# Rotary stage of a hybrid encoder layer: inverse roots on ScalarE, the wide addition on GpSimd, three buffers for products

### Which function is being tuned?

```python
q = rms_norm(q.reshape(b, s, N_Q_HEADS, HEAD_DIM), q_norm)     # 8 heads of 64
k = rms_norm(k.reshape(b, s, N_KV_HEADS, HEAD_DIM), k_norm)    # 2 heads of 64
q = apply_axial_rope(q, tables)                                # x1*c - x2*s, x1*s + x2*c
k = apply_axial_rope(k, tables)
scale = 1.0 / math.sqrt(HEAD_DIM)
...
scores = jnp.einsum('bqhgd,bkhd->bhgqk', q_blk, k) * scale
p = jax.nn.softmax(scores, axis=-1)

def rms_norm(x, g):
    return x * lax.rsqrt(jnp.mean(x * x, axis=-1) + EPS) * g
```

### What does the change do?

The inverse roots of all ten heads are formed on ScalarE as exp(-0.5 ln(ss/64 + eps) - 0.5 ln 8). The factor 1/sqrt(8), once in the queries and once in the keys, gives the 1/8 of the scores. The addition of the 512 query columns goes from VectorE to GpSimd. The products have three buffers in place of two, the two copies of queries and keys on ScalarE become one, and the order of the steps on ScalarE, VectorE and GpSimd is another. TensorE's program is as before.

```diff
-        t1b = [aview(15 * KB + 512 + j * 2560, 2560, F32) for j in range(2)]
+        t1b = [aview(o, 2560, F32) for o in (15 * KB + 512, 18 * KB, 81 * KB)]
...
 # GpSimd
-                def head_root(T):
...
+                def add_halves(T):
                     n = s * NT + T
+                    pool.wait_ge(s_qc, 2 * n + 2)
+                    pool.wait_ge(s_qs, 2 * n + 2)
+                    pool.tensor_tensor(out=t1b[T % 3][:, 0:512], in0=t1b[T % 3][:, 0:512], in1=t2b[T % 2][:, 0:512],
+                                       op=ALU.add).then_inc(s_qadd, 1)
+
+                sin_mul(0)
                 for T in range(NT):
-                    sin_mul(T)
-                    head_root(T)
+                    if T + 1 < NT:
+                        sin_mul(T + 1)
+                    add_halves(T)
...
 # ScalarE
-                    act.activation(out=qkb[T % 3][:, 0:512], in_=bank(b0), func=AF.Copy).then_inc(s_qev, 1)
                     act.wait_ge(s_kvmm, n + 1)
-                    act.activation(out=qkb[T % 3][:, 512:640], in_=bank(b0 + 1, 128, 128), func=AF.Copy)
+                    act.activation(out=qkb[T % 3], in_=pp[T % 3][:, 0:640], func=AF.Copy).then_inc(s_qev, 1)
...
-                    if T >= 2:
-                        act.wait_ge(s_rot, n - 1)
-                    act.activation(out=t1b[T % 2], in_=qkb[T % 3], func=AF.Square).then_inc(s_qsq, 1)
+                    if T >= 3:
+                        act.wait_ge(s_rot, n - 2)
+                    act.activation(out=t1b[T % 3], in_=qkb[T % 3], func=AF.Square).then_inc(s_qsq, 1)
+
+                def inverse_roots(T):
+                    n = s * NT + T
+                    act.wait_ge(s_qss, n + 1)
+                    act.activation(out=ql[T % 2][:, 0:10], in_=qss[T % 2][:, 0:10], func=AF.Ln, scale=1.0 / 64,
+                                   bias=eps_t[:]).then_inc(s_qln, 1)
+                    act.wait_ge(s_qln, n + 1)
+                    act.activation(out=qr[:, T, :], in_=ql[T % 2][:, 0:10], func=AF.Exp, scale=-0.5,
+                                   bias=eighth[:]).then_inc(s_qr, 1)
...
                 copy(0)
                 square_heads(0)
                 copy(1)
+                square_heads(1)
+                inverse_roots(0)
                 for T in range(NT):
-                    if T + 1 < NT:
-                        square_heads(T + 1)
                     if T + 2 < NT:
                         copy(T + 2)
+                        square_heads(T + 2)
+                    if T + 1 < NT:
+                        inverse_roots(T + 1)
                     evac(T)
...
 # VectorE, finish(T)
-                    dve.tensor_tensor(out=t1[:, 0:512], in0=t1[:, 0:512], in1=t2[:, 0:512], op=ALU.add).then_inc(s_qadd, 1)
...
                 sums(0)
+                rotate(0)
+                sums(1)
                 for T in range(NT):
-                    rotate(T)
                     if T + 1 < NT:
-                        sums(T + 1)
+                        rotate(T + 1)
+                    if T + 2 < NT:
+                        sums(T + 2)
                     finish(T)
```

More of the change, by code:

```diff
@@ L107, in build_program @@
         qss = [sb("qss%d" % i, [128, 16], F32) for i in range(2)]
-        qv = [sb("qv%d" % i, [128, 16], F32) for i in range(2)]
-        qr = [sb("qr%d" % i, [128, 8], F32) for i in range(2)]
-        rk = sb("rk", [128, NT, 2], F32)
+        ql = [sb("ql%d" % i, [128, 16], F32) for i in range(2)]
+        qr = sb("qr", [128, NT, 10], F32)
+        eps_t = sb("eps_t", [128, 1], F32)
+        eighth = sb("eighth", [128, 1], F32)
         pp = [st.enter_context(nc.psum_tensor("pp%d" % i, [128, 1024], F32)) for i in range(4)]
@@ L213, in build_program @@
         s_qss = sem("q_ss_done")
-        s_qv = sem("q_var_done")
+        s_qln = sem("q_ln_done")
         s_qr = sem("q_rstd_done")
@@ L218, in build_program @@
         s_qadd = sem("q_add_done")
+        s_kadd = sem("k_add_done")
+        s_hconst = sem("head_const_done")
         s_rot = sem("rot_done")
@@ L349, in pool_program @@
             pool.memset(nhalf[:], -0.5).then_inc(s_nhalf, 1)
+            pool.memset(eps_t[:], EPS).then_inc(s_hconst, 1)
+            pool.memset(eighth[:], -0.5 * math.log(8.0)).then_inc(s_hconst, 1)
             pool.wait_ge(s_nhalf, 1)
@@ L390, in sin_mul @@
                     if T >= 2:
-                        pool.wait_ge(s_qadd, 3 * (n - 1))
+                        pool.wait_ge(s_qadd, n - 1)
+                        pool.wait_ge(s_kadd, n - 1)
                     for c0, heads, tab in ((0, 8, sin_q), (512, 2, sin_k)):
@@ L397, in sin_mul @@
                         pool.tensor_tensor(out=tdst, in0=qsrc, in1=sinb, op=ALU.mult).then_inc(s_qs, 1)
-                def head_root(T):
+                def add_halves(T):
                     n = s * NT + T
[L401 to L406, removed]
-                    if T >= 2:
[L408 to L412, removed]
+                    pool.wait_ge(s_qc, 2 * n + 2)
[3 more added lines that the diff above has]
+                sin_mul(0)
                 for T in range(NT):
-                    sin_mul(T)
-                    head_root(T)
+                    if T + 1 < NT:
+                        sin_mul(T + 1)
+                    add_halves(T)
                 pool.wait_ge(s_qc, (s + 1) * 2 * NT)
-                pool.wait_ge(s_qadd, (s + 1) * 3 * NT)
+                pool.wait_ge(s_rot, (s + 1) * NT)
                 pool.dma_start(out=wout_a, in_=wout_d[512:1024, :].rearrange("(c p) f -> p c f", p=128)).then_inc(s_wouta, 16)
@@ L816, in evac @@
                                    func=AF.Copy).then_inc(s_kTe, 1)
+                if s == 0:
+                    act.wait_ge(s_hconst, 2)
                 copy(0)
@@ L832, in attention @@
                 act.wait_ge(s_qc, (s + 1) * 2 * NT)
-                act.wait_ge(s_qadd, (s + 1) * 3 * NT)
+                act.wait_ge(s_qadd, (s + 1) * NT)
+                act.wait_ge(s_rot, (s + 1) * NT)
                 for i in range(256):
@@ L839, in attention @@
                     act.wait_ge(s_st, n0 + i + 1)
-                    act.activation(out=PT[i % 3][:], in_=pp[i % 2][:, :], func=AF.Exp, scale=rk[:, kc, kv:kv + 1]).then_inc(s_pt, 1)
+                    act.activation(out=PT[i % 3][:], in_=pp[i % 2][:, :], func=AF.Exp, scale=qr[:, kc, 8 + kv:9 + kv]).then_inc(s_pt, 1)
             for T in range(4):
@@ L981, in sums @@
                     if T >= 2:
-                        dve.wait_ge(s_qv, n - 1)
-                    dve.tensor_reduce(out=qss[T % 2][:, 0:8], in_=t1b[T % 2][:, 0:512].rearrange("p (f h d) -> p h f d", f=2, h=8),
+                        dve.wait_ge(s_qln, n - 1)
+                    dve.tensor_reduce(out=qss[T % 2][:, 0:8], in_=t1b[T % 3][:, 0:512].rearrange("p (f h d) -> p h f d", f=2, h=8),
                                       axis=AX.XY, op=ALU.add)
-                    dve.tensor_reduce(out=qss[T % 2][:, 8:10], in_=t1b[T % 2][:, 512:640].rearrange("p (f h d) -> p h f d", f=2, h=2),
+                    dve.tensor_reduce(out=qss[T % 2][:, 8:10], in_=t1b[T % 3][:, 512:640].rearrange("p (f h d) -> p h f d", f=2, h=2),
                                       axis=AX.XY, op=ALU.add).then_inc(s_qss, 1)
@@ L989, in rotate @@
                     n = s * NT + T
-                    t1, t2 = t1b[T % 2], t2b[T % 2]
                     dve.wait_ge(s_qss, n + 1)
@@ L994, in rotate @@
                         cosb = tab[:, T, :].rearrange("p (f d) -> p f d", f=2).unsqueeze(2).broadcast_to([128, 2, heads, 32])
-                        dve.tensor_tensor(out=t1[:, c0:c0 + w].rearrange("p (f h d) -> p f h d", f=2, h=heads),
+                        dve.tensor_tensor(out=t1b[T % 3][:, c0:c0 + w].rearrange("p (f h d) -> p f h d", f=2, h=heads),
                                           in0=qkb[T % 3][:, c0:c0 + w].rearrange("p (f h d) -> p f h d", f=2, h=heads),
@@ L1007, in finish @@
                     for dup in range(2):
[L1008 to L1012, removed]
+                        ins = dve.tensor_tensor(out=krot[T % 2][:, :, dup, :].rearrange("p h (f d) -> p f h d", f=2),
+                                      in0=t1b[T % 3][:, 512:640].rearrange("p (f h d) -> p f h d", f=2, h=2),
+                                      in1=t2b[T % 2][:, 512:640].rearrange("p (f h d) -> p f h d", f=2, h=2),
+                                      op=ALU.add)
+                    ins.then_inc(s_kadd, 1)
+                    dve.wait_ge(s_qadd, n + 1)
                     dve.wait_ge(s_qr, n + 1)
-                    rq_b = qr[T % 2][:].unsqueeze(1).unsqueeze(3).broadcast_to([128, 2, 8, 32])
+                    rq_b = qr[:, T, 0:8].unsqueeze(1).unsqueeze(3).broadcast_to([128, 2, 8, 32])
                     dve.tensor_tensor(out=qrot[T % 2].rearrange("p (h f d) -> p f h d", h=8, f=2),
-                                      in0=t1[:, 0:512].rearrange("p (f h d) -> p f h d", f=2, h=8), in1=rq_b,
```

(1 more changed line is left out.)

### What does the profiler show before the change?

One profiled execution on the slowest core, in us unless ns is written; L12 is line 12 of the kernel. 1 busy time (PEld: TensorE's weight loads), 2 busy tenths in 40 slices (PEclk: granted clock), 3 DMA queues, 4 the chain that ended last, 5 costly groups with the idle time before them and its releaser, 6 DMA issues.

```text
span 3002.5 us, 38650 instructions; the slowest of 8 cores (2997.2 to 3002.5 us)
## 1 busy us (share of the span) xinstructions
PE 2733.6 (91%) x13005; PEld 1173.9 (39%) x13258; DVE 1448.7 (48%) x1862; ACT 1086.0 (36%) x1465; POOL 313.6 (10%) x360
## 2 busy tenths in 40 slices
PE   5999999875999899999989999989669998999998
PEld 2444444432222344444434444444322223444443
DVE  2534345364544654435544433545644545544355
ACT  3211123225999621112422111331369994211122
POOL 1000000066000100000000000001740000000000
PEclk9999999898999999999999999999989999999999
DMA  8232202212000306232452222041020002232202
GB/s 189 29 57 43 43 1 60 46 29 31 1 1 1 43 8 84 29 43 71 107 127 43 43 43 43 1 92 43 1 30 1 1 1 43 29 57 43 43 29 84
DMA packets 84411, 128.15 MB, mean 43 GB/s; under 512 B 12032, under 2 KB 59392, under 8 KB 84224
## 3 DMA queue, kind: packets, MB, share of 16 engines
q0 software_dynamic: 70256, 77.21, 18.1%
q1 hardware_dynamic: 13968, 48.47, 4.9%
HBM read 186.09 MB, written 16.78 MB: 68 GB/s over the span
## 4 chain that ended last, share of the span: by engine, by line
PE 85%; issue 6%; POOL 4%; DVE 3%; ACT 2%; DMA 1%; DVEq 0%; SPq 0%; POOLq 0%; ACTq 0%
PE pp L505 20%; PE pp L480 20%; PE pp L486 20%; PE pp L669 9%; PE pp L653 7%; PE pp L597 2%; POOL arena L397 2%; PE pp L453 1%; PE pp L681 1%; PE pp L537 1%; DMA x_sb<-x 1%; PE pp L582 1%; PE pp L542 1%; PE pp L586 1%; DVE hbufs L868 1%
## 5 line engine op out<-in xcount | busy, mean ns | idle before, releaser
L901 DVE TENSOR_TENSOR arena<-pp,arena 128x512 bf16<-128x512 f32 x352 | 243.2, 691 | 930.3 <-PE pp L486 906.6
L480 PE MATMUL pp<-hm,arena 128*128 128x512 bf16 x2750 | 663.9, 380 | 28.7 <-ACT hm L715 14.8
L727 ACT ACTIVATE arena<-pp 128x512 f32<-128x512 f32 x352 | 210.0, 597 | 1323.5 <-PE pp L480 1320.0
L486 PE MATMUL pp<-hm,arena 128*128 128x512 bf16 (+1 forms) x2772 | 663.0, 380 | 2.3
L505 PE MATMUL pp<-arena 128*128 128x512 bf16 (+1 forms) x2749 | 649.5, 380 | 8.8 <-DVE x_sb L918 4.5
L918 DVE SCALAR_TENSOR_TENSOR x_sb<-pp,x_sb 128x512 f32<-128x512 f32 x768 | 522.5, 691 | 124.5 <-PE pp L505 116.2
L840 ACT ACTIVATE arena<-pp,rk 128x1024 bf16<-128x1024 f32 x512 | 516.2, 1214 | 2.4 <-PE pp L653 2.3
L480 PEld LDWEIGHTS pp<-hm,arena 128*128 128x128 bf16 (+1 forms) x2816 | 274.0, 99 | 357.7 <-issue 40.1
L505 PEld LDWEIGHTS pp<-arena 128*128 128x128 bf16 (+1 forms) x2816 | 271.9, 97 | 356.4 <-issue 67.0
L486 PEld LDWEIGHTS pp<-hm,arena 128*128 128x128 bf16 (+1 forms) x2816 | 277.5, 99 | 331.9 <-issue 3.5
L1036 DVE RECIPROCAL arena<-pp 64x512 f32<-64x512 f32 x64 | 214.7, 3355 | 280.6 <-PE pp L669 279.6
(11 more groups left out here) (96 smaller groups left out, 1401.9 us busy)
## 6 DMA issues: line engine op xcount, KB each, us to landing
arena<-ffn_w_gate POOLq DMA_DIRECT2D x20, 1024.0 KB, 12.6
arena<-ffn_w_up POOLq DMA_DIRECT2D x20, 1024.0 KB, 17.2
arena<-ffn_w_down POOLq DMA_DIRECT2D x20, 1024.0 KB, 9.4
x_sb<-x SPq DMA_DIRECT2D x32, 512.0 KB, 10.5
y<-arena SPq DMA_DIRECT2D x32, 512.0 KB, 3.8
arena<-csmat SPq DMA_DIRECT2D x16, 512.0 KB, 8.4
arena<-w_in POOLq DMA_DIRECT2D x4, 1024.0 KB, 10.4
arena<-w_out POOLq DMA_DIRECT2D x4, 1024.0 KB, 13.2
```

The costliest lines, as they stand in the source:

```text
L480: ins = pe.matmul(bank(gb, fsz), lhsT=wg[b][:, dc, ci * 128:ci * 128 + fsz], rhs=hm[:, dc, tb * 512:(tb + 1) * 512], start=(dc == 0), stop ...
L486: ins = pe.matmul(bank(ub, fsz), lhsT=wu[b][:, dc, ci * 128:ci * 128 + fsz], rhs=hm[:, dc, tb * 512:(tb + 1) * 512], start=(dc == 0), stop ...
L727: act.activation(out=silubuf[U % 2][0:fsz, :], in_=bank(0 if U % 2 == 0 else 2, fsz), func=AF.Silu).then_inc(s_silu, 1)
L901: dve.tensor_tensor(out=actbuf[i % 2][0:fsz, ci, :], in0=bank(1 if U % 2 == 0 else 3, fsz), in1=silubuf[U % 2][0:fsz, :], op=ALU.mult).the ...
```

### What were the times without the change?

| | value |
|---|---|
| median of three runs | 3003.86 us (3003.66 to 3006.42) |
| profiled execution, its own time | 3004.07 us |
| span of the slowest core in it | 3002.5 us |
| busy share: TensorE, VectorE, ScalarE, GpSimd | 91%, 48%, 36%, 10% |
| rotary stage of the first sequence, first copy to last copy of the transposes | 637.4 to 730.3 us |
| GpSimd busy from 640 to 700 us, in that stage | 56.50 of 60 us |
| VectorE, TensorE, ScalarE busy from 640 to 700 us | 42.64, 35.32, 25.83 us |
| granted TensorE clock from 640 to 700 us | 0.91 of full speed |
| function-table load on ScalarE at the start of attention | 1.28 us |

### What was expected?

The prediction took GpSimd to bound the rotary stage at 5.81 us a tile. After the change, a one-tile loop of 8.4 us, with smaller terms, adds 30 us a sequence, 60 us in all: 3063 us, range 3040 to 3092 us.

### What happened to the run time?

The edit cost 2.8% of the run time.

The changed kernel takes 3089.5 us in the median; the ratio to the kernel before is 1.0284, with a 95% interval of 1.0264 to 1.0304. It is slower by about 86 us.

A forecast was written before the change was run, and what follows sets the result against it.

The forecast's parts named there:

- the new order on VectorE: Rotary stage: summing squares of tile T+2 before finishing tile T closes the loop in one tile, where it spanned two.
- the ring's TensorE part: Rotary stage, end of one last multiplication to end of key-value projection: 3.35 us at a warm clock, 5.03 us colder.
- The rest: Rotary stage after the projection: copy, square and hand-overs 1.9 us; sums, key additions, last multiplication 2.1 us; waiting 0.2 us.
- the whole ring: One rotary tile through TensorE, ScalarE and VectorE: 7.5 us warm, 9.2 us cold, taken as 8.4 us.
- the cold case: TensorE's stretch from last multiplication to key-value projection at a colder clock: 5.03 us, read from 684.09 to 689.12.
- the forecast's cold ring: One rotary tile with all parts of the loop added up at the colder clock: 9.2 us.
- thirteen tiles in the ring: Rotary stage: thirteen tiles of a sequence run in the one-tile loop, 13 x 2.6 = 34 us more.
- Lead-in up to the first tile: Start of the rotary stage: a longer lead-in adds about 4 us a sequence.
- The last two tiles: End of the rotary stage: two tiles outside the loop give back about 7 us a sequence.
- The table load gone from the start of attention: Start of attention: it no longer loads its function table, saving 1 us a sequence.
- the table loads: ScalarE in the rotary stage: loads for logarithm and exponential, if each needs one, fall into its wait for the transposes.
- The rival named: Rotary stage: projection runs ahead of transposes, no loop closes; about 4 us a tile, kernel 2945 us; faster given 0.05.

### Why was the prediction right, and where it was off?

The forecast was slower, 3063 us, in a range of 3040 to 3092 us; 3089.5 us lies 2.5 us inside its upper end.

The main cause was the one forecast: the new order on VectorE. It sums the squares of tile T+2 before it finishes tile T (key additions and last multiplication). Those squares wait for TensorE's projection of T+2, which stands in TensorE's program behind the transposes of T-1, and those wait for the finish of T-1. So projection, copy, square, sums and finish run one after another in every tile, a ring of waits that comes back to VectorE within one tile: 9.47 us a tile in place of 5.88. Swapping VectorE's two steps back, and nothing else, took the kernel from 3089.5 to 2989.0 us, 0.5% below the kernel before. Putting the order alone into the kernel before took it to 3112 us. Projecting one tile earlier, with VectorE's order left as changed, gave 2989.8 us.

That GpSimd and VectorE now slow each other was no part of the forecast, and it isn't the cause. VectorE's wide (512-column) cosine product did grow from 0.70 to 1.69 us on average, but it falls into VectorE's wait of 4.4 to 6.3 us for the squares. With the projection one tile earlier it still took 1.69 us, and the loss was gone. Giving the wide addition back to VectorE, which leaves GpSimd less to do, made the kernel slower, 3113 us; there a tile lasted 10.1 to 10.6 us whether its two cosine products took 0.89 or 2.22 us.

The step that was off is the size of the ring's TensorE part, from the end of one last multiplication to the end of the key-value projection. The forecast took 3.35 us for it at a warm clock and 5.03 us at a colder one, and 8.4 us for the whole ring. The rest, from the end of the key-value projection to the end of the last multiplication, was put at 4.2 us and came to 3.9 us (8.57 us less 4.68 us in one tile, 10.07 us less 6.16 us in another). TensorE's part came to 5.6 us on average (9.47 less 3.9). The 5.03 us was taken as the cold case, but it was read in a tile where the clock rose on the way (granted 0.50 from 686 to 687 us, 0.80 from 687.00 to 689.12 us). In the kernel after, TensorE was idle 4.05 to 4.43 us ahead of the transposes of each tile but the first, and the granted clock was 0.72 over these tiles, against 0.89 before. From the first transpose to the last projection it took 5.9 us in seven of thirteen tiles, at 1.2 GHz nearly throughout (6.16 us with the hand-over in one), and 4.4 to 4.8 us in six; in the kernel before it took 3.1 us in eight of thirteen and 4.4 to 4.8 us in five. Why tiles with the same idle time ahead of them differ is not shown: 4.15 us stood ahead of 4.44 and of 5.93 us.

So a tile of 9.47 us is longer even than the forecast's cold ring of 9.2 us. With that ring the forecast's own sum would come to about 3084 us (13 x 3.4 = 44 us, less 4 us for the other terms, twice). That 3089.5 us is inside the range is due to the margin on top, and in that part luck.

The terms of the sum, for the first sequence: thirteen tiles in the ring, forecast +34 us, measured +46.6 us (123.09 less 76.46). Lead-in up to the first tile, forecast +4, measured +2.3 (11.16 less 8.85). The last two tiles, forecast -7, measured -3.4 (6.27 less 9.66); for these two the forecast gave no rows. The table load gone from the start of attention, forecast -1, measured -1.3 (1.58 less 2.86). Together 44.3 us, where 30 us were forecast.

That the table loads would fall into ScalarE's wait for the transposes did not hold. The trace has one load of 1.28 us in the stage for logarithm and exponential together, and none at the start of attention. The Trainium skill says the same of the two functions, on its page "ScalarE: Activation LUTs" (section "Table sets: the hidden batching unit"): one shipped set holds both. But the load, at 636.59, and the roots of tile 0 stand ahead of ScalarE's copy of tile 2. That copy starts 3.62 us after the one of tile 1, which came 2.60 us after the one of tile 0, and VectorE then waits 1.07 us for the squares of tile 2. By these starts an estimated 1.0 us of the lead-in is due to them.

The rival named, a projection that runs ahead of the transposes, was forecast to bring the kernel to about 2945 us. Made true, it gave 2989.8 us: without the projection a ring still closes in one tile, through ScalarE, which copies out the transposes of a tile before it copies and squares the next projection. A tile takes 5.49 us there, not the 4 us that the engines' own work would allow.

### What carries over to other kernels?

Before steps are moved on an engine that runs them in order, follow the ring: from the moved step back through every engine's program order to the last thing that the same engine did. If it closes within one tile, the parts add up and the busy time per engine no longer sets the pace; count how many tiles a turn of the ring spans. Here the ring also cost clock: with TensorE idle for over 4 us in each turn its own share took 4.4 to 5.9 us, in part or all of it at 1.2 GHz, and never the 3.1 us that most tiles had before. So give that share a bound with all of it at 1.2 GHz, and not only the length that one tile of the old profile had.

### What did the runs show of the hardware beyond the forecast?

Products with two inputs on VectorE and GpSimd slow one another, and not always alike. In the lead-in of the kernel after, VectorE's two cosine products took 0.89 us at 635.06, with GpSimd at rest until 635.89, and GpSimd's two sine products 1.69 us at 633.29, while VectorE did no more than sum squares. Side by side, in one tile of that kernel, they took 2.22 us and 2.45 us, begun at 679.83 and 679.46. With the wide addition back on VectorE, ten of fourteen tiles had the same, and four had 0.89 us on VectorE and 2.80 us on GpSimd (begun at 706.57 and 706.20). GpSimd began 0.37 us ahead in both cases; what decides between them is not shown. The Trainium skill, page "SBUF — State Buffer", section "Who interferes with whom", states that a VectorE instruction with two SBUF inputs contends with a GpSimd instruction that reads SBUF. These lengths agree with that.

Ten inverse roots per partition cost 0.6 us as logarithm and exponential on ScalarE (290 and 303 ns), and 2.5 us as two powers on GpSimd in the kernel before (1.80 us for eight columns, 0.71 us for two).
